# Feed-forward column blocks in groups of 8, 8 and 6 instead of 6, 8 and 8

## The chip, the core and the metric

The kernel is one launch on one core of a Trainium2 chip. The metric is the device time of that core in microseconds (us); the profile is that of one such execution. TensorE (PE) does the matrix products, VectorE (DVE), ScalarE (ACT) and GpSimd (POOL) work beside it, each in its own program order, and SyncE (SP) issues most loads. They meet only at semaphores.

## What is computed

One layer of a hybrid decoder for 512 prompt tokens and 32 sample tokens together, in float32, model width 1024, feed-forward width 2816:

```python
def swiglu(x, w1, w3, w2):
    return (jax.nn.silu(x @ w1) * (x @ w3)) @ w2
def ffn_half_step(x, w1, w3, w2, g, b):
    return layer_norm(ALPHA * x + 0.5 * swiglu(x, w1, w3, w2), g, b)
...
hp = ffn_half_step(xp, ffn1_w1[l], ffn1_w3[l], ffn1_w2[l], ln1_g[l], ln1_b[l])
mp, pu, pk, pv = mixer_prompt(hp, w_in[l], ...)
hp = layer_norm(ALPHA * hp + mp, ln2_g[l], ln2_b[l])
xp = ffn_half_step(hp, ffn2_w1[l], ffn2_w3[l], ffn2_w2[l], ln3_g[l], ln3_b[l])
```

The same steps run for the sample tokens. The mixer (pooling, windowed attention, gates, output projection) is not touched by the change.

## The kernel before

Activations lie feature-major: 8 tiles of 128 features by 544 tokens, the tokens cut into two column halves c = 0, 1 of 272. Every float32 operand is split into a high and a low part, so each 128x128 weight tile gives three products of 128x128 by 128x272 (high x high, high x low, low x high). Weights arrive by DMA in four buffers (`raw`); ACT writes the high part (L759 for a whole unit, L779 for half a block) and DVE subtracts it to get the low part (L1071, L1078).

A feed-forward has 22 column blocks of 128 hidden features. The first two are computed plainly; the other 20 are taken two at a time as "pairs" (one pair for w1, the next for w3), each by seven half-size block products (Strassen's scheme; L1673 to L1675, L779, the sums on DVE). `GROUPS_F` cuts the 22 blocks into groups. After the up-projection of a group comes its down-projection: for each of the 8 output tiles s and each token half c a *part* (s, c), whose products run over the k column blocks of the group, that is 3 x 8 = 24 products for a group of 8 and 18 for a group of 6 (`part`, L1599 to L1601). The first three parts of a group are cut: a "head" without the last two blocks, and a "tail" with these, so that the heads cover the last blocks' arrival in `hid`.

What happens to a part's result depends on the group. In the first, ACT copies it out with a factor 0.5 (L828) and DVE adds ALPHA times the residual (L1193). In the second, DVE adds it to `y` (L1208). In the last, the layer norm runs beside the products, in `last_down`. The order of parts there is (0,0) ... (7,0), then (0,1) ... (7,1), and for each of them stands:

- DVE adds the part to `y` (L1208, called the evacuation below).
- POOL adds `y` tiles into `fsum` (L660). In part (3, c), two blocks before its end, PE multiplies the sum of the first two tiles by a mean matrix (L1695, "the shift product"); ACT copies the result (L792).
- DVE subtracts it from `y` (L1226, L1233), ACT squares (L800), POOL adds the squares (L666).
- Inside part (1,1), behind its second block, PE forms mean and mean square of half c = 0 (L1705, L1707, "the statistics products"), and DVE and ACT normalise that half (L1242 to L1266, L804) while PE goes on with c = 1. In the first feed-forward ACT then writes scaled copies (L813, L814) and DVE the low part `act_lo` (L1276), which the mixer's first products need. The statistics products of c = 1 stand inside the mixer's second unit; in the second feed-forward they end the kernel (L1705 to L1712).
- In the same queues ACT and DVE split the next weights: units 4 to 7 of this down-projection beside (0,0) to (3,0), and in the first feed-forward the mixer's units 0, 1 and 2 beside (4,0), (5,0) and (5,1).

All engine programs are written out by the host in this order; nothing is scheduled at run time. `FIRST_F` gives a group's first column block, `FIRST_PAIR` its first pair; `home` gives the buffer of a split weight, and `load` issues a load in two halves.

Of the kernel before, what the change touches and what calls it, by code (L numbers as in the profile page):

```python
# [57 lines left out]
SLOTS = 4  # L58
RAWS = 4
# [3 lines left out]
DOWN = KD  # L63
MIX1 = 42


GROUPS_F = (6, 8, 8)
FIRST_F = (0, 6, 14)
PLAIN = 4
FIRST_PAIR = (0, 4, 12, 20)  # L70
PAIRS = FIRST_PAIR[-1]
PRODS = 7 * PAIRS
HEADS = 3
# [210 lines left out]
def program(nc, a, out):  # L284
    ctx = ExitStack()
    with ctx:
# [200 lines left out]
        def home(u):  # L487

            down = is_down(u)
            if down:  # L490
                li, g, i = down
                if g < len(GROUPS_F) - 1 or i < 2:
                    return ring(((0 if li else 2) + i) % SLOTS)
                if i < SLOTS:
                    w = (x_w, s_w)[i - 2]
                    return w[:, 0], w[:, 1]
                flat = t_op[:, i - SLOTS].rearrange("p h k t -> p h (k t)")
                return tuple(flat[:, h, 0:D].rearrange("p (k n) -> p k n", k=KD) for h in range(2))
            if FFN2_BASE <= u < FFN2_BASE + 2:
                i = u - FFN2_BASE  # L500
                return near_w[:, 2 * i], near_w[:, 2 * i + 1]
            if FFN2_BASE - SLOTS <= u < FFN2_BASE:
                return spare[u - (FFN2_BASE - SLOTS)]
            return ring(u % SLOTS)
# [36 lines left out]
        @block.sync  # L541
        def _(sp):

            def units(w):
                return w.rearrange("u p k n -> p u (k n)")

            flat = raw[:, :, :, :].rearrange("p r k n -> p r (k n)")

            def load(slot, src, i, kn):

                row = slice(slot, slot + 1)
                for k0 in (0, kn // 2):
                    part = slice(k0 * P, (k0 + kn // 2) * P)
                    sp.dma_start(flat[:, row, part], src[:, i:i + 1, part]).then_inc(raw_in[slot], 16)

            def raw_free(n):

                if n < RAWS:
                    return
                item = ITEMS[n - RAWS]  # L560
                if item[0] == "unit":
                    sp.wait_ge(lo_done, item[1] + 1)
                    return
                _, li, pair, h = item
                if h == 0:
                    sp.wait_ge(sum_done, 4 * (PAIRS * li + pair + 1))
                sp.wait_ge(op_lo, PRODS * li + POS[pair, 4 if h else 2] + 1)

            def ffn_loads(li, up, downs):
                n_up = 0  # L570
                for i, item in enumerate(ffn_items(li)):
                    n = FFN_LOAD[li] + i
                    if n == 3:
                        for j in range(X0, len(X_PARTS)):
                            load_x(j)
                    if n == 6:
                        for c in range(2):
                            sp.dma_start(y[:, :, tok(c)], a["x"][c]).then_inc(y_in, 16)
                    down = is_down(item[1]) if item[0] == "unit" else None
                    if n:  # L580
                        raw_free(n)
                        if down:
                            o = down[1] * DOWN + down[2]
                            load(n % RAWS, downs[o >= DOWN], o if o < DOWN else o - DOWN, GROUPS_F[down[1]])
                        else:
                            load(n % RAWS, up, n_up, KD)
                    n_up += not down

            def load_x(j):
                c, k0, k1 = X_PARTS[j]  # L590
                sp.dma_start(xin[c][:, k0:k1, :], a["x"][c, :, k0:k1, :]).then_inc(x_in[j], 16)

            up1 = units(a["ffn1_up"])
            load_x(0)
            sp.dma_start(flat[:, 0:1, 0:D // 2], up1[:, 0:1, 0:D // 2]).then_inc(first_in, 16)
            for j in range(1, X0):
                load_x(j)
            for k in (D // 2, 3 * D // 4):
                sp.dma_start(flat[:, 0:1, k:k + D // 4], up1[:, 0:1, k:k + D // 4]).then_inc(raw_in[0], 16)
            ffn_loads(0, up1, [units(a[f"ffn1_down{i}"]) for i in range(2)])  # L600


            wide, proj, w_out = units(a["mix_wide"]), units(a["mix_proj"]), units(a["w_out"])
            n_proj = 0
            for m in range(MIX1):
                u = MIX_BASE + m
                n = load_of(u)
                raw_free(n)
                i = n_proj if is_proj(m) else m - n_proj
                load(n % RAWS, proj if is_proj(m) else wide, i, NG if is_proj(m) else KD)  # L610
                n_proj += is_proj(m)
            for o in range(KD):
                n = load_of(WO_BASE + o)
                raw_free(n)
                load(n % RAWS, w_out, o, KD)
            ffn_loads(1, units(a["ffn2_up"]), [units(a[f"ffn2_down{i}"]) for i in range(2)])


            for c, k0, k1 in Y_PARTS:

                sp.wait_ge(aff_done[c], 2 * KD + (min(k1, LAST_AFFINE) if c else k1))
                if c and k1 > LAST_AFFINE:
                    sp.wait_ge(aff_v_done, k1 - LAST_AFFINE)
                sp.dma_start(out["y"][c, :, k0:k1, :], y[:, k0:k1, tok(c)]).then_inc(stored, 16)

            sp.wait_ge(stored, 16 * len(Y_PARTS))
            sp.wait_ge(side_stored, 16 * SIDE_STORES)
# [1286 lines left out]
def laid_out(inputs):  # L1914

    x = {name: np.asarray(v) for name, v in inputs.items()}
    tokens = np.concatenate([x["x_prompt"][0], x["x_sample"].reshape(NS, D)])

    def features(rows):
        return rows.T.reshape(-1, P, rows.shape[0]).transpose(1, 0, 2)  # L1920

    def tiles(w, cols):
        return w[:, cols].reshape(-1, P, len(cols)).transpose(1, 0, 2)

    def span(o):
        return np.arange(o * P, (o + 1) * P)

    arrays = {"x": np.stack([features(tokens[c * C:(c + 1) * C]) for c in range(2)])}
    for l in ("ffn1", "ffn2"):
        w1, w3, w2 = (x[f"{l}_w{i}"][0] for i in (1, 3, 2))  # L1930
        blocks = [(f, w) for f in range(2) for w in (w1, w3)]
        blocks += [(f + h, w) for f in range(2, NF, 2) for w in (w1, w3) for h in range(2)]
        arrays[f"{l}_up"] = np.stack([tiles(w, span(f)) for f, w in blocks])
        downs = [[tiles(w2[f0 * P:(f0 + n) * P], span(o)) for o in range(DOWN)] for f0, n in zip(FIRST_F, GROUPS_F)]
        arrays[f"{l}_down0"], arrays[f"{l}_down1"] = np.stack(downs[0]), np.stack(downs[1] + downs[2])
    w_in, wide, proj = x["w_in"][0], [], []
    first = [g * P for g in reversed(range(NG))] + [VOFF, KOFF]
    attn = x["w_attn_out"][0].reshape(KV, GQ, HD, D).transpose(1, 0, 2, 3).reshape(GQ * P, D)
    for m in range(MIX1):
        o = (m - U_GB) // 2 if m >= U_GB else m - (U_PA if m >= U_PA else U_GA)  # L1940
        if m < U_Q:
            wide.append(tiles(w_in, first[m] + np.arange(P)))
        elif m < U_GA:
            cols = np.concatenate([QOFF + (kv * GQ + m - U_Q) * HD + np.arange(HD) for kv in range(KV)])
            wide.append(tiles(w_in, cols))
        elif is_proj(m):
            proj.append(tiles(x["w_pool_out"][0] if m < U_GB else attn, span(o)))
        else:
            wide.append(tiles(w_in, GOFF + (m >= U_GB) * D + span(o)))
    arrays["mix_wide"], arrays["mix_proj"] = np.stack(wide), np.stack(proj)  # L1950
    arrays["w_out"] = np.stack([tiles(x["w_out"][0], span(o)) for o in range(KD)])
    rows = [x[f"ln{i}_{n}"][0].reshape(KD, P) for i in (1, 2, 3) for n in "gb"] + [x["pool_scale"][0].reshape(NG, P)]
    arrays["vecs"] = np.concatenate(rows).T
    arrays["k_ctx"] = x["cache_k_win"][0].reshape(CTXK, P).T
    arrays["pool_ctx"] = features(x["cache_pool_u"][0].reshape(DB * BUF, POOLW)).reshape(P, NG * DB * BUF)
    for name in ("pool_w_grp", "attn_sinks", "cache_pool_u", "cache_k_win", "cache_v_win"):
        arrays[name] = x[name]
    return {name: np.ascontiguousarray(v) for name, v in arrays.items()}
# [32 lines left out]
```

## Time and profile before

| | |
|---|---|
| Median of 3 runs | 1074.63 us (1074.51 to 1075.79) |
| The profiled execution | 1075.23 us, of which span 1073.3 us |
| PE busy | 1044.4 us, 97% |
| DVE, ACT, POOL busy | 809.3, 479.4, 109.8 us |
| Mean granted PE clock | 0.990 |

The page's busy time of PE is modelled and includes overlaps. Below, PE's pace is read from the start times of consecutive products, and a wait from the idle time in brackets that the timeline puts behind an instruction, with the engine, tile and line that ended it. Times are counted from the span's start.

### The profile page before, as it was taken

What the parts mean: (1) busy time and instruction counts of PE and PEld (TensorE: products, weight loads), DVE (VectorE), ACT (ScalarE), POOL (GpSimd) and SP (SyncE); (2) the same over time, 40 slices, a digit from 0 to 9 for tenths busy, and PEclk for the clock granted to TensorE, in tenths of its full rate; (3) what the DMA queues carried; (4) which work ended last, traced back from release to release, by engine and by line L of the source; (5) the groups of instructions that cost most, each with busy time, mean ns of one, the idle gap of its engine ahead of it and who ended that gap; (6) DMA issues with size and microseconds to landing.
All of it is one profiled execution on the core that took longest, in us unless ns stands there. A gap on an engine that the chain in (4) does not pass through costs nothing.

```text
span 1073.3 us, 20761 instructions
## 1 busy us (share of the span) xinstructions
PE 1044.4 (97%) x8177; PEld 1027.4 (96%) x8177; DVE 809.3 (75%) x1313; ACT 479.4 (45%) x846; POOL 109.8 (10%) x120
## 2 busy tenths in 40 slices
PE   8999999999999989999999999989999999999995
PEld 8999999999999979998899999979999999999994
DVE  6994999548997775986555576998589973799766
ACT  5543555225554443474542252545355531455423
POOL 2000000000002435000000025300000000000053
PEclk9999999999999999999999999989999999999998
DMA  9232432313234132210132251112332332222302
GB/s 330 104 103 94 144 99 99 117 61 119 79 118 140 58 121 91 77 60 30 52 98 79 99 177 41 40 53 88 107 109 87 111 118 79 80 100 98 118 1 84
DMA packets 60064, 103.70 MB, mean 97 GB/s; under 512 B 6648, under 2 KB 19256, under 8 KB 59944
## 3 DMA queue, kind: packets, MB, share of 16 engines
q1 hardware_dynamic: 58656, 97.94, 27.3%
q0 software_dynamic: 1312, 4.44, 1.3%
q8 instruction: 66, 1.08, 0.4%
q14 instruction: 30, 0.25, 0.1%
HBM read 99.86 MB, written 3.68 MB: 96 GB/s over the span
## 4 chain that ended last, share of the span: by engine, by line
PE 86%; DVE 7%; issue 2%; ACT 2%; POOL 1%; DMA 1%; SPq 0%; DVEq 0%; POOLq 0%; ACTq 0%
PE psum L1599 15%; PE psum L1601 15%; PE psum L1600 14%; PE psum L1673 13%; PE psum L1674 13%; PE psum L1675 13%; DVE y L1252 1%; DVE y L1266 1%; DVE stat L1257 1%; PE psum L1809 1%; DVE act_lo L1276 1%; PE psum L1825 1%; DMA xin<-in_x 1%; POOL fsum L660 1%; PE psum L1842 0%
## 5 line engine op out<-in xcount | busy, mean ns | idle before, releaser
L1673 PE MATMUL psum<-t_op,ring_hi 128*128 128x272 f32 x640 | 185.3, 290 | 4.8 <-DVE ring_lo L1078 2.7
L1675 PE MATMUL psum<-t_op,ring_lo 128*128 128x272 f32 x640 | 185.8, 290 | 0.0
L1674 PE MATMUL psum<-t_op,ring_hi 128*128 128x272 f32 x640 | 185.1, 289 | 0.0
L1071 DVE TENSOR_TENSOR ring_lo<-raw,ring_hi 128x1024 fp32r<-128x1024 f32 (+2 forms) x87 | 97.1, 1117 | 100.8 <-ACT ring_hi L759 100.7
L1599 PE MATMUL psum<-act_hi,ring_hi 128*128 128x272 f32 x512 | 150.8, 295 | 7.2 <-DVE act_lo L1276 4.0
L1601 PE MATMUL psum<-act_hi,ring_lo 128*128 128x272 f32 x512 | 148.7, 290 | 0.0
L1600 PE MATMUL psum<-act_lo,ring_hi 128*128 128x272 f32 x512 | 148.2, 289 | 0.0
L1599 PE MATMUL psum<-hid,ring_hi 128*128 128x272 f32 x512 | 147.4, 288 | 0.0
L1600 PE MATMUL psum<-hid,ring_hi 128*128 128x272 f32 x512 | 147.1, 287 | 0.0
L1601 PE MATMUL psum<-hid,ring_lo 128*128 128x272 f32 x512 | 146.8, 287 | 0.0
L779 ACT ACTIVATE ring_hi<-sums 128x512 fp32r<-128x512 f32 x160 | 99.8, 629 | 103.7 <-PE psum L1675 68.3
L1673 PE MATMUL psum<-act_hi,ring_hi 128*128 128x272 f32 x480 | 139.1, 290 | 0.0
L1674 PE MATMUL psum<-act_lo,ring_hi 128*128 128x272 f32 x480 | 138.8, 289 | 0.0
L1675 PE MATMUL psum<-act_hi,ring_lo 128*128 128x272 f32 x480 | 138.3, 288 | 0.0
L759 ACT ACTIVATE ring_hi<-raw 128x1024 fp32r<-128x1024 f32 (+2 forms) x87 | 81.5, 937 | 113.2 <-PE psum L1601 96.7
L1673 PEld LDWEIGHTS psum<-t_op,ring_hi 128*128 128x128 f32 x640 | 121.3, 190 | 5.5 <-issue 5.5
L1674 PEld LDWEIGHTS psum<-t_op,ring_hi 128*128 128x128 f32 x640 | 121.6, 190 | 0.0
L1675 PEld LDWEIGHTS psum<-t_op,ring_lo 128*128 128x128 f32 x640 | 121.4, 190 | 0.0
L1078 DVE TENSOR_TENSOR ring_lo<-sums,ring_hi 128x512 fp32r<-128x512 f32 x160 | 106.9, 685 | 4.9 <-ACT ring_hi L779 4.6
L1599 PEld LDWEIGHTS psum<-act_hi,ring_hi 128*128 128x128 f32 x512 | 97.3, 190 | 12.2 <-issue 6.2
L1600 PEld LDWEIGHTS psum<-act_lo,ring_hi 128*128 128x128 f32 x512 | 97.5, 190 | 0.0
L1601 PEld LDWEIGHTS psum<-act_hi,ring_lo 128*128 128x128 f32 x512 | 97.2, 190 | 0.0
(247 smaller groups left out, 2446.1 us busy)
## 6 DMA issues: line engine op xcount, KB each, us to landing
raw<-in_ffn_up SPq DMA_DIRECT2D x175, 256.0 KB, 2.9
raw<-in_ffn_down SPq DMA_DIRECT2D x64, 256.0 KB, 2.9
raw<-in_mix_wide SPq DMA_DIRECT2D x52, 256.0 KB, 2.9
raw<-in_ffn_down SPq DMA_DIRECT2D x32, 192.0 KB, 2.4
raw<-in_mix_proj SPq DMA_DIRECT2D x32, 128.0 KB, 2.2
raw<-in_w_out SPq DMA_DIRECT2D x16, 256.0 KB, 2.9
y<-in_x SPq DMA_DIRECT2D x2, 1088.0 KB, 11.4
xin<-in_x SPq DMA_DIRECT2D x3, 544.0 KB, 7.4
```

Of the source, the lines that this page charges most:

```text
L660: pool.tensor_tensor(fsum[:, c, :], first, y[:, o, tok(c)], ALU.add).then_inc(fsum_done[c], 1)
L759: act.activation(home(u)[0][:, 0:kn, :], raw[:, n % RAWS, 0:kn, :], ACT.Copy).then_inc(hi_done, 1)
L779: act.activation(op_home(li, i)[0], op_source(li, i), ACT.Copy).then_inc(op_hi, 1)
L1071: dve.tensor_tensor(lo[:, 0:kn, :], raw[:, n % RAWS, 0:kn, :], hi[:, 0:kn, :], ALU.subtract) \
L1078: dve.tensor_tensor(lo, op_source(li, i), hi, ALU.subtract).then_inc(op_lo, 1)
L1252: ins = dve.tensor_tensor(half, half, mean, ALU.subtract)
L1599: pe.matmul(o, w[0][:, k, :], x(k, 0), start=k == 0, stop=False)
L1600: pe.matmul(o, w[0][:, k, :], x(k, 1), start=False, stop=False)
L1601: ins = pe.matmul(o, w[1][:, k, :], x(k, 0), start=False, stop=k == kn - 1)
L1673: pe.matmul(o, w[0][:, k, :], x[0], start=k == 0, stop=False)
L1674: pe.matmul(o, w[0][:, k, :], x[1], start=False, stop=False)
L1675: ins = pe.matmul(o, w[1][:, k, :], x[0], start=False, stop=k == HK - 1)
```

## The change

The groups become 8, 8 and 6 blocks. The first group now has six pairs instead of four, the last six instead of eight. The formula for a down weight's buffer follows the new pair counts, and the down weights of groups 1 and 2 lie together in one array, because they now have the same size.

```diff
-GROUPS_F = (6, 8, 8)
-FIRST_F = (0, 6, 14)
+GROUPS_F = (8, 8, 6)
+FIRST_F = (0, 8, 16)
 PLAIN = 4
-FIRST_PAIR = (0, 4, 12, 20)
+FIRST_PAIR = (0, 6, 14, 20)
...
                 if g < len(GROUPS_F) - 1 or i < 2:
-                    return ring(((0 if li else 2) + i) % SLOTS)
+                    return ring(((7 * FIRST_PAIR[g + 1] + 4 * li) // 2 + i) % SLOTS)
...
                             o = down[1] * DOWN + down[2]
-                            load(n % RAWS, downs[o >= DOWN], o if o < DOWN else o - DOWN, GROUPS_F[down[1]])
+                            last = down[1] == len(GROUPS_F) - 1
+                            load(n % RAWS, downs[last], down[2] if last else o, GROUPS_F[down[1]])
...
-        arrays[f"{l}_down0"], arrays[f"{l}_down1"] = np.stack(downs[0]), np.stack(downs[1] + downs[2])
+        arrays[f"{l}_down0"], arrays[f"{l}_down1"] = np.stack(downs[0] + downs[1]), np.stack(downs[2])
```

Two places of the instruction order show it. The first is SP's queue in the first feed-forward: loads of up-projection blocks (`ffn1_up`) and of down weights (`ffn1_down0`, `ffn1_down1`), two issues a block. Before:

```order
L554 DMA raw<-in_ffn1_up 128x512 x6
L578 DMA y<-in_x 128x8x272 x2
L554 DMA raw<-in_ffn1_up 128x512 x12
L554 DMA raw<-in_ffn1_down0 128x384 x16
L554 DMA raw<-in_ffn1_up 128x512 x32
L554 DMA raw<-in_ffn1_down1 128x512 x16
L554 DMA raw<-in_ffn1_up 128x512 x32
L554 DMA raw<-in_ffn1_down1 128x512 x16
```

And with the change:

```order
L554 DMA raw<-in_ffn1_up 128x512 x6
L578 DMA y<-in_x 128x8x272 x2
L554 DMA raw<-in_ffn1_up 128x512 x20
L554 DMA raw<-in_ffn1_down0 128x512 x16
L554 DMA raw<-in_ffn1_up 128x512 x32
L554 DMA raw<-in_ffn1_down0 128x512 x16
L554 DMA raw<-in_ffn1_up 128x512 x24
L554 DMA raw<-in_ffn1_down1 128x384 x16
```

Eight issues (four blocks) of up weights have moved from the last group to the first, and the short down weights (768 columns) from the first to the last. The second place is DVE's queue in the last group of the first feed-forward, from the low part of the last hidden block (L1188, with the change L1189, since lines behind the edit stand one lower) over the evacuations of (0,0) to (4,0). Before:

```order
L1188 TENSOR_TENSOR hid<-p,hid 128x544
L1208 SCALAR_TENSOR_TENSOR y<-psum,y 128x272
L1071 TENSOR_TENSOR t_op<-raw,t_op 128x1024
L1208 SCALAR_TENSOR_TENSOR y<-psum,y 128x272
L1071 TENSOR_TENSOR t_op<-raw,t_op 128x1024
L1208 SCALAR_TENSOR_TENSOR y<-psum,y 128x272
L1071 TENSOR_TENSOR t_op<-raw,t_op 128x1024
L1208 SCALAR_TENSOR_TENSOR y<-psum,y 128x272
L1226 TENSOR_TENSOR p<-y,stat 128x816
L1233 TENSOR_TENSOR p<-y,stat 128x272
L1071 TENSOR_TENSOR t_op<-raw,t_op 128x1024
L1208 SCALAR_TENSOR_TENSOR y<-psum,y 128x272
```

And with the change:

```order
L1189 TENSOR_TENSOR hid<-p,hid 128x544
L1209 SCALAR_TENSOR_TENSOR y<-psum,y 128x272
L1072 TENSOR_TENSOR t_op<-raw,t_op 128x768
L1209 SCALAR_TENSOR_TENSOR y<-psum,y 128x272
L1072 TENSOR_TENSOR t_op<-raw,t_op 128x768
L1209 SCALAR_TENSOR_TENSOR y<-psum,y 128x272
L1072 TENSOR_TENSOR t_op<-raw,t_op 128x768
L1209 SCALAR_TENSOR_TENSOR y<-psum,y 128x272
L1227 TENSOR_TENSOR p<-y,stat 128x816
L1234 TENSOR_TENSOR p<-y,stat 128x272
L1072 TENSOR_TENSOR t_op<-raw,t_op 128x768
L1209 SCALAR_TENSOR_TENSOR y<-psum,y 128x272
```

Order and number are the same; only the four splits of units 4 to 7 are narrower. The layer norm's own instructions keep their sizes.

## Rows read from the trace of the kernel before

**Rows 1.** The page's first part: busy us, share of the span, instructions.
```profile
PE 1044.4 (97%) x8177; PEld 1027.4 (96%) x8177; DVE 809.3 (75%) x1313; ACT 479.4 (45%) x846; POOL 109.8 (10%) x120
```

**Rows 2.** Busy by stretch: length, PE, PEld, DVE, ACT, POOL, clock, DMA, GB/s.
```profile
14.40:329.50 315.10, 315.10 (x2519) 315.10 (x2518) 256.67 (x409) 145.43 (x244) 7.06 (x13) 1.00 0.34 115
724.20:1008.00 283.80, 283.80 (x2269) 283.80 (x2268) 225.16 (x364) 128.15 (x218) 0.00 (x0) 1.00 0.30 100
```

**Rows 3.** PE's timeline, end of feed-forward 1: start, length, instruction, idle before.
```profile
329.58 0.28 PE L1599 MATMUL psum<-hid,ring_hi 128*128 128x272 f32 x1
...
332.57 0.29 PE L1599 MATMUL psum<-hid,ring_hi 128*128 128x272 f32 x1
...
341.07 0.73 PE L1695 MATMUL psum<-fsum,mean_w 128*128 128x272 f32 x2
...
358.71 0.73 PE L1707 MATMUL psum<-p,mean_w 128*128 128x272 f32 x2
...
382.71 0.39 PE L1599 MATMUL psum<-act_hi,ring_hi 128*128 128x272 f32 x1 [1.12 <-DVE act_lo L1276]
...
385.46 0.70 PE L1705 MATMUL psum<-fsum,mean_w 128*128 128x272 f32 x2
...
397.93 0.36 PE L1599 MATMUL psum<-act_hi,ring_hi 128*128 128x272 f32 x1 [2.43 <-DVE act_lo L1276]
```

**Rows 4.** Timeline of DVE and POOL, evacuations of (0,0) and (1,0), feed-forward 1.
```profile
337.32 0.44 DVE L1208 SCALAR_TENSOR_TENSOR y<-psum,y 128x272 f32<-128x272 f32 x1 [3.14 <-issue]
337.67 1.22 DVE L1071 TENSOR_TENSOR t_op<-raw,t_op 128x1024 fp32r<-128x1024 f32 x1
338.81 0.43 DVE L1208 SCALAR_TENSOR_TENSOR y<-psum,y 128x272 f32<-128x272 f32 x1
...
339.33 1.69 POOL L660 TENSOR_TENSOR fsum<-y 128x272 f32<-128x272 f32 x1 [230.87 <-DVE y L1208]
```

**Rows 5.** Groups of instructions by shape: the narrow splits, busy us and mean ns.
```profile
L1071 DVE TENSOR_TENSOR ring_lo<-raw,ring_hi 128x768 fp32r<-128x768 f32 x16 | 15.2, 958 | 7.2 <-ACT ring_hi L759 7.2
L759 ACT ACTIVATE ring_hi<-raw 128x768 fp32r<-128x768 f32 x16 | 13.3, 838 | 5.4 <-PE psum L1675 5.4
```

**Rows 6.** Timeline: evacuation of (6,0), POOL's last sum of half 0.
```profile
354.72 0.43 DVE L1208 SCALAR_TENSOR_TENSOR y<-psum,y 128x272 f32<-128x272 f32 x1
...
357.88 0.78 POOL L666 TENSOR_TENSOR p<-p 128x272 f32<-128x272 f32 x1
```

**Rows 7.** Timeline of ACT and DVE, normalising half 0 of feed-forward 1.
```profile
366.89 0.62 ACT L813 ACTIVATE act_hi<-y,vecs 128x272 fp32r<-128x272 f32 x1 [5.47 <-DVE y L1266]
...
378.33 1.04 ACT L759 ACTIVATE ring_hi<-raw 128x1024 fp32r<-128x1024 f32 x1
...
381.37 2.48 DVE L1276 TENSOR_TENSOR act_lo<-y,act_hi 128x544 fp32r<-128x544 f32 x2
```

**Rows 8.** Timeline of PE, DVE and POOL, last group of feed-forward 2.
```profile
1019.57 0.73 PE L1695 MATMUL psum<-fsum,mean_w 128*128 128x272 f32 x2
...
1029.41 0.77 POOL L666 TENSOR_TENSOR p<-p 128x272 f32<-128x272 f32 x1
...
1037.03 0.62 PE L1707 MATMUL psum<-p,mean_w 128*128 128x272 f32 x2
...
1046.38 0.44 DVE L1208 SCALAR_TENSOR_TENSOR y<-psum,y 128x272 f32<-128x272 f32 x1 [1.23 <-PE psum L1601]
...
1048.73 3.36 POOL L666 TENSOR_TENSOR p<-p 128x272 f32<-128x272 f32 x3 [0.36 <-ACT p L800]
...
1059.76 0.72 PE L1712 MATMUL psum<-p,mean_w 128*128 128x272 f32 x2
```

**Rows 9.** Busy by stretch behind two waits of PE, columns as in Rows 2.
```profile
397.90:407.50 9.60, 8.41 (x59) 7.59 (x60) 4.34 (x7) 5.18 (x17) 2.33 (x2) 1.00 0.13 42
...
714.60:724.20 9.60, 8.53 (x36) 8.24 (x37) 9.53 (x17) 2.38 (x4) 0.00 (x0) 0.50 0.25 82
```

**Rows 10.** PE's timeline at the second of these waits.
```profile
714.61 0.57 PE L1673 MATMUL psum<-t_op,ring_hi 128*128 128x272 f32 x1 [2.74 <-DVE ring_lo L1078]
```

## The prediction

> **What bounds the kernel now.** I read the page first: PE is busy for 97% of the span [rows 1]. That is a share over stages, so I went to the stretches. From 14.40 to 329.50, which holds all of the first feed-forward but its last down-projection, PE is busy 315.10 of 315.10 us; the same stretch of the second is full too, 283.80 of 283.80 [rows 2]. The reader sees that nothing waits there: neither the first group's parts of 18 products nor the second's parts of 24. Then I read PE's timeline where the last group ends. There PE does wait: 1.12 us at 382.71 and 2.43 us at 397.93, both for `act_lo` from DVE [rows 3], which is the end of the layer norm. So inside a feed-forward TensorE sets the time, and at its end the layer norm's queue on DVE, ACT and POOL does, with products of the last group as its cover. The change makes that cover thinner.
>
> **What moves.** From 329.58 to 332.57 PE starts 24 products [rows 3], so a product costs 0.1246 us. In the last group 16 parts lose 6 products each, in the first group 16 parts gain 6: 96 products, 11.96 us a feed-forward. The total of products stays. The first group has no idle time to take them into [rows 2], so it grows by the full 11.96 us. It brings no new wait, I say, since the second group already runs parts of 24 in the full stretch, with the same splits and loads of 256 KB. (If that cover failed, a split of 1.22 us [rows 4] would show between parts.) Four more blocks of up weights are loaded early and four fewer late, in the same queue order; the buffer formula and the joined array cost nothing. The question is then how much of 11.96 us the last group gives back. I cut it at three events, since between them PE and the queue run in parallel and the slower decides.
>
> *First feed-forward, start to shift product.* Before: 329.58 to 341.07 [rows 3], for 90 products (heads 54, tails 18, then 18 of (3,0)). Now 66, so PE could save 24 products, 2.99 us. But the shift product needs POOL's first sum, which ran from 339.33 for 1.69 us, to 341.02 [rows 4]: PE is held by it already. The first evacuation comes 18 head products sooner, 337.32 - 2.24 = 335.08. The next follows 1.49 us later, less 0.26 because the split between them shrinks from 1.22 to 0.96 [rows 4, 5]: 336.31. POOL starts 0.52 later and takes 1.69: 338.52, product at 338.57. Given back: 2.50.
>
> *Shift product to second statistics product.* Before: 341.07 to 358.71, 17.64 us [rows 3], with 132 products between; now 102, so PE could save 3.74. But POOL's last sum for that half ends at 357.88 + 0.78 = 358.66 [rows 6], 0.05 before PE takes it: the queue (evacuation, deviation, square, mixer split, one after the other) has no slack. Its last link began with the evacuation of (6,0) at 354.72 [rows 6], 13.65 after the shift. In it only unit 7's split shrinks, about 0.2 on ACT and 0.3 on DVE [rows 4, 5]; the mixer's splits keep 1024 columns. Given back: 0.50, and PE waits about 3.2 us here.
>
> *From there to the mixer.* Behind the statistics product nothing in the queue depends on the group's size. ACT begins the scaled copies at 366.89, behind DVE, and ends its lot of sixteen copies, four squares and a mixer split at 379.37; DVE's last two `act_lo` pieces follow from 381.37 to 383.85 [rows 7]. PE's product at 382.71 starts as the first of them ends, and 397.93 hangs on the other half in the same way [rows 3]. By products alone PE would be at the first of these places 132 x 0.1246 plus some 1.2 us for the statistics and shift products, 17.6 us, after the statistics; the queue needs 382.71 - 358.71 = 24.0. So PE waits about 6.4 us and this stage gives back nothing; the upper bound is those 42 of its products, 5.23 us. I take 0, as the wait is there already.
>
> First feed-forward: 11.96 - 2.50 - 0.50 = **+9.0 us**.
>
> *Second feed-forward.* It has no mixer splits. To the shift product the rows have the same pattern, 2.50 back. From there to the statistics 1019.57 to 1037.03, 17.46 us; PE could save 3.74. POOL has the fifth square summed at 1029.41 + 0.77, 10.6 after the shift [rows 8], and then four sums are left of 0.77 to 1.03 each: 13.7 to 14.7 against PE's 13.7. I take 3.6 back. From there to the last product, 1037.03 to 1059.76, 22.73 us, PE could save 42 products, 5.23, reaching 17.5. POOL's three sums at 1048.73 took 3.36; they come 1.2 earlier, because DVE no longer waits 1.23 for PE at 1046.38 [rows 8]: 10.5 to 13.9 after the statistics. Six sums remain, 4.6 to 6.2 us, taken as 5.0; then two more products, 0.9. That is 19.8, so 2.9 back (bounds 1.7 and 5.2). Together 11.96 - 2.50 - 3.6 - 2.9 = **+3.0 us**.
>
> *POOL's own price.* The same sum of 272 columns takes 0.77 us where DVE is idle and 1.69 beside a split [rows 4, 8]. The Trainium skill (GPSIMD Engine Reference, Specifications and Instruction dispatch) says that GpSimd shares its memory interface with VectorE and contends with two-input VectorE instructions, and gives some 2.5 cycles an element at 1.2 GHz as floor, which I estimate to be 0.57 us. The trace agrees with the first and stays above the second. By the floor the queue would no longer hold PE in the second feed-forward, which is the third rival below, priced there from rows.
>
> *The clock.* After a wait of 2.74 us before 714.61 the granted clock was 0.50 until 724.20, the lower of its two levels (1.2 instead of 2.4 GHz), and 36 products took 8.53 us of PE, 0.24 each [rows 9, 10]. After the wait of 2.43 us at 397.93 it stayed at 1.00 [rows 3, 9]. The new wait of 6.4 us ahead of the mixer is longer than both, so I expect the lower level behind it. From 382.71 PE does 15 products up to the statistics of the other half at 385.46, in 2.75 us [rows 3]; at 0.24 they take 3.6, and the statistics products 0.4 longer: +1.2 us on the chain to `act_lo`. The rest falls into the wait that ended at 397.93. Bounds: 0, and half of 9.6 us, 4.8. The Trainium skill (TensorE: Matmul & The Clock Gate, HAM oscillation) has the same rule, that an idle array is throttled and warms up again under load; by it the time would be the forecast's, without it 1.2 us less.
>
> **Sum.** 9.0 + 3.0 + 1.2 = 13.2 us on the profiled execution, 1075.23 to 1088.4. That execution lies 0.6 above the median of 1074.63, so **1087.8 us**.
>
> **Rivals.**
> 1. The clock stays up: 1086.6. For it: the full clock after 2.43 us [rows 9].
> 2. The clock falls twice, also behind the wait at the statistics, and a whole low stretch of 4.8 us lies on the path: 9.0 + 3.0 + 4.8 = 16.8, 1091.4. Against it: PE has slack after the statistics.
> 3. POOL keeps to 0.77 us a sum: the shift products come 0.5 sooner twice, and the end goes at PE's pace, 2.3 less: 12.0 - 3.3 = 8.7, 1083.3, or 1.2 more with the clock's fall.
> 4. No change: the queue follows PE, because it waits for PE's parts. Then all 11.96 come back, 1074.6. For it: 1.23 of waiting for PE in [rows 8]; against it 0.05 of slack in [rows 6].
> 5. Faster: the narrower splits free ACT and DVE ahead of `act_lo`, and the waits of 1.12 and 2.43 go: -3.6, 1071.0. It decides only if the queue gets some 12 us shorter up to the mixer, the products' saving; I count about 1.3 (0.26, 0.5, and as much in units 4 to 6 beside PE).
>
> **How the numbers follow.** Forecast 0.48, rival 1 0.22, rival 2 0.10, rival 3 0.13, rivals 4 and 5 0.04 and 0.03. The range runs from rival 3, less 0.8 for a shorter queue, to rival 2: 1082.5 to 1091.5. About 0.2%, 2.1 us, is what a measurement here can tell from no change: slower 0.93, same 0.04, faster 0.03.
>
> **What would show it.** In the changed profile: both long stretches still full, each 12 us longer. PE waiting for POOL about 0.7 us at the shift product, 3 us at the statistics of half 0 in the first feed-forward, 2 us at the very end; 5 to 6 us for `act_lo` in the mixer's first unit, then a granted clock of 0.5 for some us. The distance from the statistics to the second `act_lo` wait's end stays at 39 us. I am wrong if that distance shrinks with the parts, if DVE's or ACT's rows shorten where widths did not, or if PE waits within the first group.

## The result, and the profile after

The changed kernel took 1090.89 us (median, 1088.12 to 1091.14) against 1074.57 us for the kernel before on the same chip. The ratio over all runs is 1.0145, with a 95% interval of 1.0133 to 1.0157 (the two medians alone give 1.0152). The run of 1088.12 us had a mean granted clock of 0.988, the other three 0.980 to 0.983. The profiled execution took 1091.14 us with a span of 1089.3, 16.0 us more than before. Lines behind the edit stand one lower in the changed kernel (L1599 is L1600 now).

The page's first part, and the two long stretches up to the last group of each feed-forward (columns as in [rows 2]):

```profile
PE 1050.5 (96%) x8177; PEld 1032.7 (95%) x8177; DVE 809.3 (74%) x1313; ACT 478.7 (44%) x846; POOL 109.4 (10%) x120
```

```profile
15.60:342.40 326.80, 326.80 (x2612) 326.80 (x2611) 257.67 (x410) 145.24 (x244) 7.06 (x13) 1.00 0.33 110
736.00:1031.70 295.70, 295.70 (x2365) 295.70 (x2364) 226.88 (x365) 129.18 (x218) 0.00 (x0) 1.00 0.29 97
```

Both are as full as in [rows 2] and longer, by the products that came to the first group. PE waits for nothing in them; all its new waits stand behind them. PE's timeline, for the places of [rows 3] in the first feed-forward:

```profile
342.44 0.28 PE L1600 MATMUL psum<-hid,ring_hi 128*128 128x272 f32 x1
...
351.13 0.73 PE L1696 MATMUL psum<-fsum,mean_w 128*128 128x272 f32 x2 [0.30 <-POOL fsum L661]
...
367.84 1.24 PE L1706 MATMUL psum<-fsum,mean_w 128*128 128x272 f32 x2 [3.17 <-POOL fsum L661]
...
368.87 1.11 PE L1708 MATMUL psum<-p,mean_w 128*128 128x272 f32 x2
...
393.26 0.60 PE L1600 MATMUL psum<-act_hi,ring_hi 128*128 128x272 f32 x1 [4.50 <-DVE act_lo L1277]
...
396.83 1.11 PE L1706 MATMUL psum<-fsum,mean_w 128*128 128x272 f32 x2
...
409.54 0.36 PE L1600 MATMUL psum<-act_hi,ring_hi 128*128 128x272 f32 x1 [2.44 <-DVE act_lo L1277]
```

The waits that replace the cover stand in the brackets: 0.30 at the shift product, 3.17 at the statistics, 4.50 ahead of the mixer. The queue's own rows have not become shorter. Its rows in the changed kernel, ACT and DVE as in [rows 7], ahead of them the first variance row:

```profile
370.02 0.44 DVE L1243 TENSOR_TENSOR stat<-psum,stat 128x272 f32<-128x272 f32 x1 [3.32 <-PE psum L1708]
...
377.44 0.62 ACT L814 ACTIVATE act_hi<-y,vecs 128x272 fp32r<-128x272 f32 x1 [5.47 <-DVE y L1267]
...
388.89 1.04 ACT L760 ACTIVATE ring_hi<-raw 128x1024 fp32r<-128x1024 f32 x1
...
391.93 2.48 DVE L1277 TENSOR_TENSOR act_lo<-y,act_hi 128x544 fp32r<-128x544 f32 x2
```

From ACT's first copy to its mixer split it is 11.45 us, against 11.44 in [rows 7]; ACT even waits the same 5.47 us for DVE. In the second feed-forward, PE and POOL at the places of [rows 8]:

```profile
1040.43 0.73 PE L1696 MATMUL psum<-fsum,mean_w 128*128 128x272 f32 x2 [0.25 <-POOL fsum L661]
...
1054.15 0.72 PE L1708 MATMUL psum<-p,mean_w 128*128 128x272 f32 x2
...
1065.20 3.37 POOL L667 TENSOR_TENSOR p<-p 128x272 f32<-128x272 f32 x3 [0.36 <-ACT p L801]
...
1072.93 0.70 PE L1706 MATMUL psum<-fsum,mean_w 128*128 128x272 f32 x2 [2.54 <-POOL fsum L661]
1073.56 1.14 PE L1708 MATMUL psum<-p,mean_w 128*128 128x272 f32 x2
...
1075.40 1.11 PE L1713 MATMUL psum<-p,mean_w 128*128 128x272 f32 x2
```

The statistics of half 0 are at PE's pace there; at the very end PE waits 2.54 us for POOL. Last, the granted clock behind the three long waits, and behind the wait of 2.74 us that both kernels have [rows 10]:

```profile
367.80:373.00 5.20, 5.16 (x19) 4.69 (x20) 2.91 (x5) 0.53 (x1) 0.61 (x1) 0.50 0.00 0
393.20:397.00 3.80, 3.74 (x16) 3.74 (x17) 2.01 (x4) 1.66 (x3) 2.78 (x5) 0.50 0.18 67
726.20:735.80 9.60, 8.49 (x36) 8.23 (x37) 9.53 (x17) 2.38 (x4) 0.00 (x0) 0.50 0.26 81
1073.00:1076.50 3.50, 3.50 (x8) 1.92 (x8) 0.00 (x0) 0.00 (x0) 0.50 (x1) 0.60 0.22 77
```

The first, second and fourth are new: in this profile TensorE goes to its lower level at three new places, where the forecast had it at one.

### The profile page after: what moved, and what is told of

The parts are those of the page before. It is cut to its first block, busy times and chain, and to the rows that moved or that the text cites. A ratio compares the mean times of both kernels' runs of the same rounds, so it can differ in the third digit from the quotient of the medians.

```text
span 1089.3 us, 20757 instructions
## 1 busy us (share of the span) xinstructions
PE 1050.5 (96%) x8177; PEld 1032.7 (95%) x8177; DVE 809.3 (74%) x1313; ACT 478.7 (44%) x846; POOL 109.4 (10%) x120
## 4 chain that ended last, share of the span: by engine, by line
PE 84%; DVE 8%; issue 3%; ACT 3%; POOL 1%; DMA 1%; SPq 0%; DVEq 0%; POOLq 0%; ACTq 0%
PE psum L1600 14%; PE psum L1602 14%; PE psum L1601 14%; PE psum L1674 13%; PE psum L1675 13%; PE psum L1676 13%; DVE y L1253 1%; DVE act_lo L1277 1%; DVE y L1267 1%; ACT y L815 1%; DVE stat L1258 1%; PE psum L1810 1%; ACT act_hi L814 1%; POOL fsum L661 1%; POOL p L667 1%
## 5 line engine op out<-in xcount | busy, mean ns | idle before, releaser
L1072 DVE TENSOR_TENSOR ring_lo<-raw,ring_hi 128x1024 fp32r<-128x1024 f32 (+2 forms) x87 | 100.4, 1154 | 103.4 <-ACT ring_hi L760 103.2
L1600 PE MATMUL psum<-act_hi,ring_hi 128*128 128x272 f32 x512 | 151.4, 296 | 11.4 <-DVE act_lo L1277 7.3
L1600 PE MATMUL psum<-hid,ring_hi 128*128 128x272 f32 x560 | 161.9, 289 | 0.0
L1601 PE MATMUL psum<-hid,ring_hi 128*128 128x272 f32 x560 | 161.4, 288 | 0.0
L1602 PE MATMUL psum<-hid,ring_lo 128*128 128x272 f32 x560 | 161.1, 288 | 0.0
L760 ACT ACTIVATE ring_hi<-raw 128x1024 fp32r<-128x1024 f32 (+2 forms) x87 | 84.2, 967 | 112.8 <-PE psum L1602 96.8
L1600 PEld LDWEIGHTS psum<-act_hi,ring_hi 128*128 128x128 f32 x512 | 98.1, 192 | 16.2 <-issue 6.2
L1602 PEld LDWEIGHTS psum<-hid,ring_lo 128*128 128x128 f32 x560 | 106.1, 190 | 0.0
L1601 PEld LDWEIGHTS psum<-hid,ring_hi 128*128 128x128 f32 x560 | 105.8, 189 | 0.2
```

Of the source, the lines that this page charges most:

```text
L760: act.activation(home(u)[0][:, 0:kn, :], raw[:, n % RAWS, 0:kn, :], ACT.Copy).then_inc(hi_done, 1)
L1072: dve.tensor_tensor(lo[:, 0:kn, :], raw[:, n % RAWS, 0:kn, :], hi[:, 0:kn, :], ALU.subtract) \
L1600: pe.matmul(o, w[0][:, k, :], x(k, 0), start=k == 0, stop=False)
L1601: pe.matmul(o, w[0][:, k, :], x(k, 1), start=False, stop=False)
L1602: ins = pe.matmul(o, w[1][:, k, :], x(k, 0), start=False, stop=k == kn - 1)
```

## Experiments

Theory A is the prediction's: the last group's products cover the layer norm's queue, and the change takes 12 us of that cover away in each feed-forward. Theory B: the larger first group costs by itself. Theory C: the falls of the clock are most of the loss. Times are medians; each ratio is taken over all runs of the two kernels on the same chip, so it can differ by up to 0.001 from that of the medians. The intervals reach 0.1 to 0.17% to either side, so a difference between two changed kernels is uncertain by some 2 us. Where an edit changes the groups, each group's down weights also get an array of their own, and DVE treats every group between the first and the last as it did the second; these lines are not shown.

**The first group alone.** Groups of 8, 6 and 8:

```diff
-GROUPS_F = (8, 8, 6)
+GROUPS_F = (8, 6, 8)
-FIRST_PAIR = (0, 6, 14, 20)
+FIRST_PAIR = (0, 6, 12, 20)
```

> One half of the change alone: groups of 8, 6 and 8 blocks. The first group grows to 8 as in the changed kernel, the last keeps 8. If the loss is the thinner cover over the last layer-norm queue (theory A), this kernel runs as the kernel before, 1074.6 us within 1.5, with the waits of before (1.1 and 2.4 us for act_lo, no wait of 3 us at the statistics). If the bigger first group costs by itself (theory B: longer lead to the first down-projection, wider splits and loads there), it is slower, 1080 to 1091 us.

Measured: 1074.92 us, ratio 1.0001 (0.9992 to 1.0010). PE's waits for `act_lo` in its timeline are those of [rows 3] within 0.05 us:

```profile
382.23 0.39 PE L1598 MATMUL psum<-act_hi,ring_hi 128*128 128x272 f32 x1 [1.14 <-DVE act_lo L1275]
...
397.45 0.36 PE L1598 MATMUL psum<-act_hi,ring_hi 128*128 128x272 f32 x1 [2.38 <-DVE act_lo L1275]
```

Theory B falls: a first group of 8 blocks is free, and the whole loss comes with the step to a last group of 6.

**Twice as many products moved.** Only an even group can hold pairs, so a last group of 4 needs a fourth group. A control with the same number of groups, and as many of 4, keeps the last at 8:

```diff
-GROUPS_F = (8, 8, 6)
+GROUPS_F = (6, 4, 4, 8)
```

> Four groups of 6, 4, 4 and 8 blocks: the last keeps 8. Control for the next run, which has the same number of groups and as many of 4. It adds 32 parts' evacuations to the kernel before and two short heads (18 products, 2.2 us) a feed-forward, which may not cover the arrival of the last hidden blocks (4.6 us in the kernel before). Theory A: 1074.6 us plus 0 to 10 us of such waits, all of them at the heads of the short groups and none new at the layer norms. Theory B: as much or less, as its first group is small.

```diff
-GROUPS_F = (8, 8, 6)
+GROUPS_F = (8, 6, 4, 4)
```

> Four groups of 8, 6, 4 and 4 blocks: the same edit with the last group thinned by twice as much against its control of 6, 4, 4, 8. 192 products, 23.9 us a feed-forward, leave the last group. Theory A: the first half of them cost 11.6 and 4.4 us in the two feed-forwards of the changed kernel; for the second half nothing is left to give back but about 1 us of narrower splits each, so 22 and 15 us, together about 37 (30 to 42) above the control. Theory B (only the size of the first group): 0 to 16 us above the control, as from 6, 8, 8 to 8, 8, 6.

Measured: the control 1080.02 us, ratio 1.0043 (1.0029 to 1.0057); the other 1113.38 us, ratio 1.0356 (1.0341 to 1.0370). Of the control's extra 5.1 us, 4.1 are waits at the heads of its four groups of 4, two in each feed-forward, 1.02 us each for the last hidden block. The timeline shows one of them, and the layer norm's first wait, which is that of before:

```profile
158.10 0.37 PE L1598 MATMUL psum<-hid,ring_hi 128*128 128x272 f32 x1 [1.02 <-DVE hid L1187]
...
384.71 0.39 PE L1598 MATMUL psum<-act_hi,ring_hi 128*128 128x272 f32 x1 [1.15 <-DVE act_lo L1275]
```

With a last group of 4 the waits at the statistics grow further:

```profile
378.06 1.25 PE L1704 MATMUL psum<-fsum,mean_w 128*128 128x272 f32 x2 [5.24 <-POOL fsum L659]
...
1074.63 0.70 PE L1704 MATMUL psum<-fsum,mean_w 128*128 128x272 f32 x2 [2.58 <-POOL fsum L659]
...
1094.29 1.25 PE L1704 MATMUL psum<-fsum,mean_w 128*128 128x272 f32 x2 [5.50 <-POOL fsum L659]
```

Between the two kernels lie 33.4 us (30 to 42 were expected) for 384 products in all, which take 47.8 us: 70% of the moved products' time is lost. In the changed kernel it is 16.3 of 23.9, 68%. Both kernels have the four waits of 1.02 us at their heads, so these do not explain the difference; the size of the last group does.

**The clock.** Products that fill PE's new waits, into a bank nobody reads. `fill` is called ahead of the statistics products of half 0 in the first feed-forward, ahead of the last ones of the second, and, with `FILL_MIX`, ahead of the fifth block of the mixer's first unit (the calls are not shown):

```diff
+FILL = {(0, 0): 11, (2, 1): 9}
+FILL_MIX = 17
...
+            def fill(li, n):
+                pe.wait_ge(combined, 4 * PAIRS * (li + 1))
+                for _ in range(n):
+                    pe.matmul(psum[:, 3, 0:P], mean_w[:, 0:P], mean_w[:, 0:P], start=True, stop=True)
```

> The changed kernel with products into an unused PSUM bank that fill most of its three new waits of PE: 11 ahead of the statistics of half 0 in the first feed-forward, 17 ahead of the fifth block of the mixer's first unit, 9 ahead of the last statistics. They wait for nothing new and their result is not read. If the falls of the granted clock behind these waits cost about 3 us together (theory A with a larger clock term than the 1.2 us of the prediction), the granted clock stays at 1.00 there and the time is 1087.5 to 1088.5 us. If the queue alone holds the end and the low clock is hidden under it, nothing changes: 1090.5 to 1091. If the clock were most of the loss (theory C), 1076 to 1082.

Measured: 1087.51 us, ratio 1.0115 (1.0102 to 1.0129), 3.4 us below the changed kernel. The stretches around the three places have the full clock now:

```profile
363.00:373.00 10.00, 9.36 (x72) 8.67 (x72) 7.34 (x13) 1.39 (x3) 3.97 (x5) 1.00 0.16 55
386.00:397.00 11.00, 8.97 (x67) 7.94 (x66) 6.35 (x10) 4.41 (x8) 7.16 (x10) 1.00 0.20 65
1066.00:1073.00 7.00, 6.30 (x42) 5.10 (x40) 2.53 (x6) 3.47 (x8) 5.05 (x7) 1.00 0.44 159
```

PE's timeline, for the distances between the places of the section on the result:

```profile
350.06 0.72 PE L1702 MATMUL psum<-fsum,mean_w 128*128 128x272 f32 x2 [0.31 <-POOL fsum L663]
...
367.42 0.73 PE L1722 MATMUL psum<-p,mean_w 128*128 128x272 f32 x2
...
406.86 0.36 PE L1602 MATMUL psum<-act_hi,ring_hi 128*128 128x272 f32 x1 [2.44 <-DVE act_lo L1279]
...
1037.90 0.72 PE L1702 MATMUL psum<-fsum,mean_w 128*128 128x272 f32 x2 [0.25 <-POOL fsum L663]
...
1071.11 0.73 PE L1722 MATMUL psum<-p,mean_w 128*128 128x272 f32 x2
...
1072.13 0.62 PE L1727 MATMUL psum<-p,mean_w 128*128 128x272 f32 x2
```

From the first shift product to the second wait's end it is 56.80 us, against 58.41 in the changed kernel, and from the second shift product to the end of the span (1085.55 and 1089.31) 47.65 against 48.88. So the falls cost about 3 us: 2.8 at these places in the two profiles, 3.4 by the medians. Theory C falls with the other 13 us of the loss. Another 1.07 us between the two profiles lies ahead of the first shift product, where the edit changes nothing.

That the clock stays up when the waits are filled bears out the Trainium skill's rule that idling throttles the array (TensorE: Matmul & The Clock Gate, HAM oscillation), here for single waits and not only for a loop of them.

**The queue ahead of the statistics.** The changed kernel with two of the mixer's splits moved behind that chain:

```diff
-NEXT_SPLITS = {(4, 0): 0, (5, 0): 1, (5, 1): 2}
+NEXT_SPLITS = {(7, 0): 0, (0, 1): 1, (5, 1): 2}
```

> The changed kernel with the splits of the mixer's units 0 and 1 taken out of the chain ahead of the statistics of half 0: they stand behind (7,0) and (0,1) instead of (4,0) and (5,0). Theory A: shift product to second statistics product falls from 17.7 us to the 13.7 to 14.2 of the second feed-forward, PE's wait there from 3.2 to under 0.5 us, and the time by about 4 us (3.5 plus the clock fall that goes with the wait), to 1086 to 1087.5. Theory B (first group) or a loss behind the statistics alone: no change, 1090.5 to 1091.

Measured: 1088.19 us, ratio 1.0119 (1.0103 to 1.0134), 2.7 us below the changed kernel, where 3.4 to 4.9 were expected. By the uncertainty of 2 us that alone would not count as a miss, but PE's timeline shows a reason for one:

```profile
350.18 0.72 PE L1696 MATMUL psum<-fsum,mean_w 128*128 128x272 f32 x2 [0.31 <-POOL fsum L661]
...
363.92 0.73 PE L1708 MATMUL psum<-p,mean_w 128*128 128x272 f32 x2
...
371.37 0.73 PE L1696 MATMUL psum<-fsum,mean_w 128*128 128x272 f32 x2 [1.44 <-POOL fsum L661]
...
389.82 0.59 PE L1600 MATMUL psum<-act_hi,ring_hi 128*128 128x272 f32 x1 [5.47 <-DVE act_lo L1277]
```

Shift to statistics is 13.74 us instead of 17.74, and the wait there is gone: the place and the cause were right. But from the statistics to the mixer it is now 25.90 us, 1.5 more than the 24.39 of the changed kernel, and a new wait of 1.44 for POOL stands at the next shift product. DVE's timeline has unit 1's split ahead of the variance:

```profile
365.23 1.21 DVE L1072 TENSOR_TENSOR ring_lo<-raw,ring_hi 128x1024 fp32r<-128x1024 f32 x1
366.36 0.43 DVE L1243 TENSOR_TENSOR stat<-psum,stat 128x272 f32<-128x272 f32 x1
```

The variance begins 2.44 us after the statistics product, instead of 1.15 in the changed kernel, which is 1.3 of the 1.5. Moving this split alone was not tried, and where the wait of 1.44 comes from was not followed up.

**All three splits moved.** As above, with unit 2 behind the last part too:

```diff
-NEXT_SPLITS = {(7, 0): 0, (0, 1): 1, (5, 1): 2}
+NEXT_SPLITS = {(7, 0): 0, (0, 1): 1}
...
             ffn(0, 0)
+            split(MIX_BASE + 2)
             split(MIX_BASE + 3)
...
+                    split(MIX_BASE + 2)
                     norm_var(0, 1)
```

> The changed kernel with all three mixer splits out of the queue: units 0 and 1 behind (7,0) and (0,1), unit 2 behind the last part (ACT behind its last square, DVE ahead of the variance). Theory A: besides the 4 us of the run before, DVE no longer waits about 3 us for ACT's split ahead of the evacuation of (6,1), so act_lo of both halves comes 2 to 3 us earlier: 1083 to 1085 us, still some 9 us above the kernel before, because the products' cover is gone. Theory B: 1088 or more.

Measured: 1083.62 us, ratio 1.0075 (1.0063 to 1.0088), as expected: 7.3 us of the 16.3 come back by order alone, with the groups of the changed kernel.

**The sums at the end.** POOL's share of the last half's sums cut from seven tiles to five:

```diff
-            return KD - 2 if (l, c) == (2, 1) else KD - 1
+            return KD // 2 if (l, c) == (2, 1) else KD - 1
...
+                    for o in range(n + 1, KD):
+                        end = o == KD - 1
+                        y_wait(pe, l, c, o)
+                        pe.matmul(psum[:, bank, 0:C], mean_w[:, 0:P], y[:, o, tok(c)], start=False, stop=end)
+                        pe.wait_ge(sq_done[c], sq_op(l, o))
+                        ins = pe.matmul(psum[:, bank ^ 1, 0:C], mean_w[:, 0:P], sq[:, sq_slot(c, o), :], start=False,
+                                        stop=end)
```

> The changed kernel with a lighter load on POOL at the very end: of the last half's sums over the eight tiles, PE takes the last three tiles itself (as products with the mean matrix, as it does before with the last one), POOL only the first five. Theory A (POOL's queue, not the products, sets the second feed-forward's end): PE's wait of 2.5 us for POOL at the last statistics goes, four more products of 0.46 us come, and with the wait goes the fall of the clock that made these products 0.9 us each: the last product starts 19.0 to 20.0 us after the first half's statistics, not 21.2, and the time is 1.3 to 2.3 us lower, 1088.6 to 1089.6. If the end hangs on the evacuations alone: 1091 or more.

Measured: 1087.60 us, ratio 1.0118 (1.0101 to 1.0135), 3.3 us below the changed kernel, more than expected. In PE's timeline the last statistics wait for nothing:

```profile
1052.26 0.68 PE L1708 MATMUL psum<-p,mean_w 128*128 128x272 f32 x2
...
1068.29 0.62 PE L1706 MATMUL psum<-fsum,mean_w 128*128 128x272 f32 x2
...
1071.49 0.62 PE L1715 MATMUL psum<-p,mean_w 128*128 128x272 f32 x2
```

From the statistics of half 0 to the last product it is 19.23 us, within the expected 19 to 20 and 2.0 below the 21.25 of the changed kernel. The other 1.3 us are not explained by this edit; they are less than the uncertainty of 2 us, and the section on the hardware has a source of such differences. POOL's queue set the end of the second feed-forward.

**A version that beats both.** The groups of before, with unit 2's split behind the last part:

```diff
-NEXT_SPLITS = {(4, 0): 0, (5, 0): 1, (5, 1): 2}
+NEXT_SPLITS = {(4, 0): 0, (5, 0): 1}
...
             ffn(0, 0)
+            split(MIX_BASE + 2)
             split(MIX_BASE + 3)
...
+                    split(MIX_BASE + 2)
                     norm_var(0, 1)
```

> The kernel before with one move: the split of the mixer's unit 2 stands behind the last part, not behind (5,1). DVE's evacuations of (6,1) and (7,1) then no longer stand behind ACT's copies and split, 2.5 us, so act_lo of half 0 comes 1 to 2 us earlier and that of half 1 2 to 3 us earlier. Theory A (the layer norm's queue holds PE at 382.71 and 397.93): 1.3 to 3.3 us faster than the kernel before, 1071.3 to 1073.3. If these waits have another cause: 1074.6.

Measured: 1071.90 us, ratio 0.9975 (0.9964 to 0.9986). In PE's timeline no wait of 1.1 us for `act_lo` of half 0 is left, the statistics of half 1 come at 383.65 instead of 385.46, and the second wait ends at 395.84:

```profile
383.65 0.62 PE L1707 MATMUL psum<-fsum,mean_w 128*128 128x272 f32 x2
...
395.84 0.36 PE L1601 MATMUL psum<-act_hi,ring_hi 128*128 128x272 f32 x1 [2.42 <-DVE act_lo L1277]
```

The wait itself is as long as before, since PE arrives earlier by as much.

## Why the prediction was right, and where its sizes were off

1087.8 us was forecast in a range of 1082.5 to 1091.5; 1090.89 was measured, 0.6 below the upper end. The mechanism, the side and the places of the waits held; by size the measurement is nearest to rival 2, which had the clock fall twice. Term by term, on the profiled executions, from the starts of the products shown here and in [rows 3, 8]:

| Stage | Forecast | Measured |
|---|---|---|
| Feed-forward 1, up to the last group | +11.96 | 342.44 - 329.58: +12.86 |
| to the shift product | -2.50 | 8.69 against 11.49: -2.80 |
| to the second statistics product | -0.50 | 17.74 against 17.64: +0.10 |
| to the second wait's end, with the clock | +1.2 | 40.67 against 39.22: +1.45 |
| Feed-forward 2, up to the last group | +11.96 | 1031.79 - 1008.14 less 11.61: +12.04 |
| to the shift product | -2.50 | 8.64 against 11.43: -2.79 |
| to the second statistics product | -3.6 | 13.72 against 17.46: -3.74 |
| to the last product | -2.9 | 21.25 against 22.73: -1.48 |
| behind it | 0 | +0.36 |
| Sum | 13.2 (rounded terms) | 16.0 |

**The moved products** cost what was said. The 0.9 us beyond it in the first feed-forward lie at the start of the kernel, which the change does not touch: there PE waited 1.75 and 1.53 us in the changed kernel's profile, 0.21 and 2.15 in that of before, and behind the second of these waits 16 instead of 12 products ran at the lower clock. PE's 201st product starts at 34.24 us instead of 33.39, and at 32.27 to 33.74 in the other eight profiles here. In the profile with groups of 8, 6, 8 that stretch ended at 329.07, earlier than before, and in the four other profiles with the changed groups at 341.36 to 341.91, so the 0.9 is not the larger first group but a chance of this execution, and no part of the forecast.

**POOL's first sum** held the shift product, by 0.3 us and not 0.7: in the changed profile, beside a narrower split, the sum took 1.41 us, not the 1.69 of [rows 4].

**The queue behind the statistics** gave back nothing, as forecast. The distance to the second wait's end did not stay at 39 us; it grew by 1.45, in three steps where products run at the lower clock: 0.39 from the statistics product to the variance (1.15 against the 0.76 of the row below), 0.82 from the mixer's 13th product to the next statistics (3.57 against 2.75), 0.24 behind these. With the waits filled, and the clock at 1.00, it is 39.44. DVE's variance in the kernel before:

```profile
359.47 0.44 DVE L1242 TENSOR_TENSOR stat<-psum,stat 128x272 f32<-128x272 f32 x1 [1.36 <-PE psum L1707]
```

The wait ahead of the mixer was 4.50 us, not 6.4, and below the 5 to 6 that the prediction named as a sign: behind the statistics 17 of PE's products ran at the lower clock, 0.227 us apart instead of 0.125, and these 1.7 us went into that wait.

**The clock term** is the one that was mis-sized, in the step that said the clock falls once, ahead of the mixer, for 1.2 us. It fell behind the waits of 3.17 and 2.54 us too. At the first statistics POOL's last sum ended at 368.41 us:

```profile
367.65 0.76 POOL L667 TENSOR_TENSOR p<-p 128x272 f32<-128x272 f32 x1
```

That is 17.28 after the shift product instead of 17.59, so the queue gave back 0.3 of the forecast 0.5. But the product that takes this sum followed 0.46 later instead of 0.05, behind two products at half clock. At the end, the last statistics products stood 0.92 us apart; from the one that takes POOL's last sum to the last of all it was 1.84 us, against 1.02 in the run with filled waits. These 0.8 are more than half of the 1.4 us missing at the end, and the lower clock also makes the 0.36 of the row behind it. With the 1.45 that is some 3 us, where the forecast had 1.2, and the run with filled waits gave about that back.

**POOL's six sums at the end** were right in length (5.0 forecast, 1068.53 to 1073.50 measured). The three before them started 11.05 us after the statistics, not 10.5, behind two scalings on DVE; that is most of the rest of the 1.4.

## What to carry to other kernels

An engine that is busy 97% of the span can still give time away if products are moved out of the one stage in which they cover another engine's chain: add up that chain by its own rows, and compare it with the cover that is left. Put the largest tiles last where a normalisation has to run beside them, and put work that is not due yet (here the next weights' splits) behind the chain and not in it. And give each new wait of TensorE a second term, for the lower clock behind it: here the three waits of 2.54 to 4.50 us cost about 1 us more each. Whether products at half rate cost anything depends on what they hold up: behind the first statistics most of them ran inside a wait that was there anyway.

## What the hardware showed that was not expected

A wait of about the same length lowers the granted clock in one execution and not in another. Behind the wait of 2.43 or 2.44 us for the second `act_lo` it stayed at 1.00 before and after the change. In the run with filled waits the stretch behind the same 2.44 us had 0.54, and it fell behind the wait of 2.38 us with groups of 8, 6, 8 as well. In the run with all three splits moved it fell even behind a wait of 1.65 us for POOL at 686.68, at the statistics of the layer norm between the mixer and the second feed-forward. Every kernel here has this wait, at 1.61 to 1.65 us, and it went without a fall in the other profiles. The three stretches:

```profile
407.90:411.60 3.70, 3.65 (x17) 3.65 (x18) 2.15 (x4) 0.47 (x2) 0.00 (x0) 0.54 0.00 0
...
398.50:401.80 3.30, 3.26 (x14) 3.26 (x15) 2.14 (x4) 0.45 (x2) 0.00 (x0) 0.50 0.00 0
...
688.10:691.40 3.30, 3.30 (x17) 3.30 (x16) 3.23 (x6) 1.63 (x2) 0.00 (x0) 0.50 0.00 0
```

How long the clock stays low differs as well. The wait at the start of the second feed-forward is 2.73 or 2.74 us in every kernel here but the one with all three splits moved, where it is 2.42. Behind it 32 products ran at some 0.23 us each in the profiles before and after the change, 18 in that of groups 8, 6, 8, and 10 in those of the last two experiments. From this wait's end to the next shift product it took 304.96 us before, 304.21 with groups of 8, 6, 8 and 303.21 in the version that beats both; with the changed groups it was 314.18, and 312.43 in the run with fewer sums on POOL. So up to 1.75 us lie between two profiles with no edit near, as much as the 1.3 us left open above. Some of the lead of the version that beats both may be of this kind too; 2.1 of its 3.0 us stand at the end of its second wait.
